# u's transfers on one queue, the second folding in another layer, weights and joins placed later

## The edit

Blocks 2 to 6 of u are regrouped by SyncE's queue alone (eight transfers there, none from ScalarE's); blocks 0, 1 and 7 stay with four on each. The folding of the second pooling layer's weights moves from stage 0 to stage 2, with its 10 pieces in the ring, its loads, its evictions and its half of the scale vector. In tile 0 the copies of the first two blocks' weights go ahead of the transfers, those of z and o behind the last read of `vt`. The output weights, and the reload of x in tiles 1 and 2, wait for the last convolution. At tile boundaries the final norm's strips and joins come later, the second join in the next stage. The last stores are made in quarters.

```diff
-FOLD_AT = {(3, 0): ((0, 0), (0, 1)), (3, 1): ((0, 2),), (3, 2): ((0, 3),),
-           (4, 0): ((0, 4), (0, 5)), (4, 1): ((0, 6),), (4, 2): ((0, 7),),
-           (6, 1): ((1, 0), (1, 1)), (6, 2): ((1, 2),), (7, 0): ((1, 3), (1, 4)), (7, 1): ((1, 5),),
-           (7, 2): ((1, 6), (1, 7))}
+FOLD_AT = {(3, 0): (0, 1), (3, 1): (2,), (3, 2): (3,), (4, 0): (4, 5), (4, 1): (6,), (4, 2): (7,)}
+def mine(e):
+    return 4 if e in (0, 1, 7) else 8
+def folds(g, e, c):
+    return [(g // 2, k) for k in FOLD_AT.get((e, c), ())] if g in (0, 2) else []
...
-                if g == 0 and e in (2, 6):
-                    f = e // 4
+                if g in (0, 2) and e == 2:
                     for i in range(10):
-                        _piece((g, "F", f, i), ("w", w_fold(f, i)), ("fold", f, 7, 1))
+                        _piece((g, "F", j, i), ("w", w_fold(j, i)), ("fold", j, 7, 1))
...
@@ tensor_program
+                                if (c, e) == (0, 0):
+                                    join(t - 1, 4, 1)
...
-                            if (c, e) == (2, 1):
+                            if (c, e) == (2, 2):
                                 strips(t, 4, 0)
-                            if (c, e) == (2, 3):
+                            if (c, e) == (2, 5):
                                 join(t, 4, 0)
-                            if (c, e) == (2, 5):
-                                strips(t, 4, 1)
                             if (c, e) == (2, 7):
-                                join(t, 4, 1)
+                                strips(t, 4, 1)
...
@@ scalar_program: shuffle_u and its call
-                for gr in range(4, 8):
+                for gr in range(mine(e), 8):
...
-                        shuffle_u(g, e)
+                        if e == 7:
+                            shuffle_u(g, e)
...
@@ gpsimd_program
-                        for i in range(10):
-                            load(0, "F", 1, i)
...
+                        if g == 2:
+                            for i in range(10):
+                                load(g, "F", 1, i)
+                            load_ab(g, 3)
                         load_ab(g, 4)
-                        load_ab(g, 5)
+                        if g > 2:
+                            load_ab(g, 5)
...
-                    for e in range(4):
-                        load(g, "O", e)
+                    q.wait_ge(m_conv, 8 * n + 8)
                     if L == 0 and t:
                         reload_x(t, 0, 0)
                         reload_x(t, 0, 1)
-                    for e in range(4, NQ):
+                    for e in range(NQ):
                         load(g, "O", e)
...
@@ sync_program
-                for gr in range(4):
+                for gr in range(mine(e)):
...
+                    if t == 0:
+                        for e in range(2):
+                            keep(g, "A", e, 1)
+                            keep(g, "A", e, 0)
                     shuffle_u(g, 0)
                     shuffle_u(g, 1)
...
+                        if t == 0:
+                            keep(g, "A", e, 1)
+                            keep(g, "A", e, 0)
                         shuffle_u(g, e)
-                        if t == 0:
-                            for ee in ((0, 1, 2) if e == 2 else (e,)):
-                                keep(g, "A", ee, 1)
-                                keep(g, "A", ee, 0)
                         if e > 2:
                             read_v(g, e - 2)
                     for e in range(6, 8):
                         write_v(g, e)
-                        if t == 0:
-                            for ee in range(4 * e - 24, 4 * e - 20):
-                                keep(g, "Z", ee)
                         read_v(g, e)
                     if t == 0:
-                        for e in range(NQ):
-                            keep(g, "O", e)
+                        for kind in "ZO":
+                            for e in range(NQ):
+                                keep(g, kind, e)
...
```

More of the change, by code:

```diff
@@ L151, in _make_ring @@
                     _ring(WIDE if (e, c) == (2, 0) else SMALL, "a", g, e, c)
[L152 to L155, removed]
+                    for j, k in folds(g, e, c):
+                        for h in range(2):
+                            _ring(SMALL, "fold", j, k, h)
         else:
@@ L310, in build_program @@
         uT = vreg[:].rearrange("r (b c) -> r b c", b=NB)
-        scr = vreg[:, 5 * TT:5 * TT + 4096].bitcast(F32)
+        scr = vreg[:, 5 * TT:5 * TT + 2048].bitcast(F32)
         stage = slot[3][:].rearrange("r k n -> r (k n)").rearrange("r (i h c) -> r i h c", i=4, h=2)
@@ L339, in build_program @@
         d_o = [[sem(f"d_o{c}_{i}") for i in range(2)] for c in range(3)]
-        d_ol = [[sem(f"d_ol{c}_{i}") for i in range(2)] for c in range(3)]
+        d_ol = [[sem(f"d_ol{c}_{i}") for i in range(4)] for c in range(3)]
         d_uph = [sem(f"d_uph{i}") for i in range(2)]
@@ L505, in fold @@
                     for i in range(10):
-                        weights(0, "F", j, i)
+                        weights(2 * j, "F", j, i)
                 for h in range(2):
@@ L637, in tensor_program @@
                             proj_ab(g, e, c)
-                            if g == 0:
-                                for fj, fk in FOLD_AT.get((e, c), ()):
-                                    fold(fj, fk)
+                            for fj, fk in folds(g, e, c):
+                                fold(fj, fk)
                             if (e, c) in STAT_AB:
@@ L754, in silu_z @@
                 lo = lo_out(t, L, c)
-                if g == 0 and c == 0 and e == 0:
+                if g in (0, 2) and c == 0 and e == 0:
                     for i in range(4):
-                        q.wait_ge(d_st[i], 64)
+                        q.wait_ge(d_st[i], 32 * (g // 2 + 1))
                 q.wait_ge(m_p, PLACE[("z", g, c, e)] + 1)
@@ L858, in scalar_program @@
                     elif L == 0:
-                        for e in range(NQ):
-                            square_x(t - 1, 4, 2, e)
+                        high(t - 1, 4, 1)
                     for c in range(3):
@@ L880, in scalar_program @@
                             else:
+                                if (c, e) == (0, 0):
+                                    root(t - 1, 4, 1)
+                                    for k in range(NQ):
+                                        square_x(t - 1, 4, 2, k)
                                 if (c, e) == (0, 1):
@@ L891, in scalar_program @@
                         tanh_b(g, e, 0)
-                        if g == 0:
-                            for fj, fk in FOLD_AT.get((e, 0), ()):
-                                fold_out(fj, fk)
+                        for fj, fk in folds(g, e, 0):
+                            fold_out(fj, fk)
                         if e == 3:
@@ L899, in scalar_program @@
                         tanh_b(g, e, 1)
-                        if g == 0:
-                            for fj, fk in FOLD_AT.get((e, 1), ()):
-                                fold_out(fj, fk)
+                        for fj, fk in folds(g, e, 1):
+                            fold_out(fj, fk)
                         if nxt:
@@ L909, in scalar_program @@
                                 head(g, e)
-                        shuffle_u(g, e)
-                        if g == 0:
-                            for fj, fk in FOLD_AT.get((e, 2), ()):
-                                fold_out(fj, fk)
+                        if e == 7:
+                            shuffle_u(g, e)
+                        for fj, fk in folds(g, e, 2):
+                            fold_out(fj, fk)
                     ys = [(c, e) for c in range(3) for e in range(NQ)]
@@ L975, in scalar_program @@
                             square_x(t, 4, c, e)
-                        high(t, 4, c)
-                        root(t, 4, c)
+                        if c == 0 or not nxt:
+                            high(t, 4, c)
+                            root(t, 4, c)
             for e in range(NQ):
@@ L1031, in evict_fold @@
             def evict_fold(j, k):
-                if (j, k) == (0, 0):
-                    q.wait_ge(d_sc, 16)
+                if k == 0:
+                    q.wait_ge(d_sc, 16 * (j + 1))
                 if 8 * j + k >= 4:
@@ L1121, in vector_program @@
                         norm(0, 0, 0)
+                    elif L == 0:
+                        low(t - 1, 4, 1)
                     for c in range(3):
@@ L1155, in vector_program @@
                                 norm(t - 1, 4, 2, range(0, 4))
-                            if g == 0:
-                                for fj, fk in FOLD_AT.get((e, c), ()):
-                                    evict_fold(fj, fk)
+                            for fj, fk in folds(g, e, c):
+                                evict_fold(fj, fk)
                             if (e, c) in CONV_AB and CONV_AB[(e, c)][1] == 1:
```

(39 more changed lines are left out.)

13 lines of the change are left out of this document (5 added, 8 removed).

## What the kernel has to compute

```python
def conformer_conv_branch(h, w_in, dw, dw_b, ln_g, ln_b, w_out):      # layers 0 and 2
    a, b, z = split(h @ w_in, 3)
    u = a * sigmoid(b)
    u = causal_depthwise_conv(u, dw, 31 taps) + dw_b
    u = silu(layernorm(u, ln_g, ln_b)) * silu(z)
    return u @ w_out

def multiscale_pool_branch(h, w_in, w_grp, b_grp, scale, w_out):      # layers 1 and 3
    u, z = split(h @ w_in, 2)
    for g, w in enumerate((2, 4, 8, 16)):
        outs.append((causal_mean(u[g], w) - u[g]) @ w_grp[g])
    y = (concat(outs) + b_grp) * scale
    return (y * silu(z)) @ w_out

for i in range(4):
    h = h + mixer_i(rmsnorm(h, norm_g[i]))
return rmsnorm(h, final_g)
```

## Where the time went without the edit

| What | Before |
|---|---|
| median time | 1981.99 us |
| profiled execution, its own time | 1985.83 us |
| its span, slowest core | 1984.3 us |
| spans of the 8 cores | 1961.4 to 1984.3 us |
| TensorE matmul busy | 1815.6 us, 92% |
| VectorE, ScalarE, GpSimd busy | 886.0, 818.8, 569.8 us |
| DMA moved | 233.09 MB, mean 117 GB/s |
| TensorE's waits for ScalarE's squares, longest | 27.1 us in all, 19.8 us at the start |
| stages g = 0, 1, 2, 3 | about 0-257, 257-419, 419-571, 571-728 us |

### One profiled run, no edit

The page is one execution under the profiler, slowest core; times in us unless marked ns, Lnnn a source line. Parts: engine busy times, 40 slices in busy tenths (PEclk is TensorE's granted clock), DMA queues, the critical chain, the costliest instruction groups (busy, mean ns, idle before and its releaser), DMA issues.

```text
span 1984.3 us, 38239 instructions; the slowest of 8 cores (1961.4 to 1984.3 us)
## 1 busy us (share of the span) xinstructions
PE 1815.6 (92%) x13522; PEld 919.1 (46%) x13693; DVE 886.0 (45%) x1398; ACT 818.8 (41%) x1396; POOL 569.8 (29%) x510
## 2 busy tenths in 40 slices
PE   3595799998989989999999999998999999999996
PEld 1253344554444545544554544454544454544453
DVE  2243272452363365265254365256337235327335
ACT  4121363342365353364343266434246334236433
POOL 4132252004353103552112542210535200425100
PEclk9798999999999999999999999999999999999998
DMA  9589935438965325841123542122872112541202
GB/s 215 113 158 186 194 85 108 91 50 170 191 195 107 92 95 156 244 166 43 49 73 81 158 141 83 48 93 67 235 256 83 46 49 50 145 130 49 60 27 117
DMA packets 196233, 233.09 MB, mean 117 GB/s; under 512 B 131696, under 2 KB 142064, under 8 KB 192080
## 3 DMA queue, kind: packets, MB, share of 16 engines
q0 software_dynamic: 39888, 116.56, 24.3%
q1 hardware_dynamic: 124160, 101.32, 19.3%
q10 hardware_dynamic: 32000, 12.74, 3.1%
HBM read 179.90 MB, written 63.08 MB: 122 GB/s over the span
## 4 chain that ended last, share of the span: by engine, by line
PE 71%; DMA 12%; DVE 8%; issue 4%; ACT 2%; SPq 2%; ACTq 1%; another core or an unknown queue 0%; POOL 0%; DVEq 0%; POOLq 0%
PE ps L434 20%; PE ps L601 17%; PE ps L525 16%; PE ps L543 10%; DMA vt<-phases 8%; PE ps L456 3%; DVE slot L999 3%; PE ps L579 2%; DVE x L1108 1%; DVE x L999 1%; PE ps L414 1%; DMA vreg<-vt 1%; DMA wbf<-wr 1%; DMA phases<-phases 1%; DVE tmp L1083 1%
## 5 line engine op out<-in xcount | busy, mean ns | idle before, releaser
L434 PE MATMUL ps<-slot,wr 128*128 128x512 bf16 (+3 forms) x2242 | 472.5, 364 | 37.6 <-DMA wr<-w 15.8
L525 PE MATMUL ps<-slot,wr 128*128 128x512 bf16 (+4 forms) x2252 | 478.7, 361 | 25.1 <-ACT slot L764 19.9
L434 PEld LDWEIGHTS ps<-slot,wr 128*128 128x128 bf16 x2304 | 220.8, 99 | 262.9 <-issue 54.2
L1250 POOL TENSOR_TENSOR cw<-band,prm_sb 128x2560 bf16<-128x2560 f32 x48 | 226.2, 4717 | 404.8 <-PE ps L456 178.7
L525 PEld LDWEIGHTS ps<-slot,wr 128*128 128x128 bf16 x2304 | 217.9, 99 | 215.6 <-issue 33.4
L764 ACT ACTIVATE slot<-ps 128x512 bf16<-128x512 f32 (+4 forms) x288 | 157.1, 551 | 282.1 <-PE ps L525 251.3
L1108 DVE TENSOR_TENSOR x<-x,ps 128x512 f32<-128x512 f32 (+1 forms) x288 | 176.5, 625 | 155.8 <-PE ps L601 155.3
L543 PE MATMUL ps<-wr,slot 128*128 128x512 bf16 (+1 forms) x1032 | 235.4, 379 | 6.6 <-DVE slot L999 5.7
L1013 DVE SCALAR_TENSOR_TENSOR phases<-tmp,ps 128x512 bf16<-128x512 f32 (+2 forms) x144 | 91.2, 636 | 332.4 <-PE ps L434 198.2
L601 PE MATMUL ps<-slot,wr 128*128 128x512 bf16 (+2 forms) x1136 | 231.1, 362 | 7.7 <-DVE hl L989 6.8
L601 PE MATMUL ps<-vreg,wr 128*128 128x512 bf16 (+3 forms) x1152 | 229.3, 357 | 9.2 <-DVE x L1108 5.3
(11 more groups left out here) (70 smaller groups left out, 1235.2 us busy)
## 6 DMA issues: line engine op xcount, KB each, us to landing
wr<-wbf POOLq DMA_DIRECT2D x192, 256.0 KB, 3.7
wr<-w POOLq DMA_DIRECT2D x116, 256.0 KB, 9.2
wbf<-wr SPq DMA_DIRECT2D x96, 256.0 KB, 7.2
wr<-wps POOLq DMA_DIRECT2D x48, 256.0 KB, 4.0
vt<-phases SPq DMA_DIRECT2D x32, 352.0 KB, 3.7
vreg<-vt SPq DMA_DIRECT2D x32, 352.0 KB, 5.1
x<-x POOLq DMA_DIRECT2D x8, 1024.0 KB, 15.0
band<-band SPq DMA_DIRECT2D x48, 160.0 KB, 5.6
```

Of the source, the lines that this page charges most:

```text
L434: mm = q.matmul(out=o[:, lo:N[c]], lhsT=wr[:, w, k * 128:k * 128 + 128], rhs=hn(g, c)[:, k, lo:], start=(k == 0), stop=(k == NQ - 1))
L525: mm = q.matmul(out=o[:, lo:N[c]], lhsT=wr[:, w, k * 128:k * 128 + 128], rhs=hn(g, c)[:, k, lo:], start=(k == 0), stop=(k == NQ - 1))
L1250: q.tensor_tensor(out=cw[w][:].rearrange("r g (c i) -> r g c i", i=P), in0=band[w][:].rearrange("r (g i) -> r g i", i=P).unsqueeze(2) .to_ ...
```

## Expected

TensorE, busy for 92% of the span, was taken as the bound. Layer 0's 40 us - 8 (layer 2) + 7 (joining) + 1 (stores) gave about 40 us, from 1982 to 1942 us; with the clock 1938 us, range 1916 to 1962.

## Measured

The edit saved 0.8% of the run time.

The changed kernel takes 1968.47 us (median of 14 executions; 1957.79 us the lowest), the kernel before on the same chip 1984.7 us. The ratio, which leaves disturbed executions out as the medians do not, is 0.992, 95% interval 0.9893 to 0.9947: about 16 us faster, where 44 us were forecast. In the profiled executions the slowest core went from 1984.3 to 1968.4 us, the mean of the eight cores from 1973.7 to 1953.7 us.

A forecast was written before the change was run, and what follows sets the result against it.

The forecast's parts named there:

- Layer 0, forecast 40 us shorter: Layer 0: pauses and slow restarts of TensorE go, 15 + 12.6 + 5.6 + 2.7 + 4, about 40 us gained.
- the load of the weights waited for a copy queued behind u's transfers: Layer 0, block 3's weights: 15.78 us pause of TensorE; with copies queued ahead, nearly all goes, counted as 15 us.
- the terms of layer 0: Layer 0: 15 us block 3's weights, 12.6 folding weights, 5.6 conv matrix, 2.7 ScalarE wait, 4 slow restarts.
- half of one wait: Layer 0: 5.33 us wait for ScalarE, counted half (2.7 us), as its issues and waits on transfers go.
- 12.6 us of waiting for its weights removed: Layer 0: TensorE's 12.63 us wait for the second folding's weights goes, as they leave the layer.
- 5.6 us for the conv matrix: Layer 0: 5.58 us wait for the conv matrix, whose loads queue behind the second folding's weights, should go too.
- Layer 2, forecast 8 us longer: Layer 2: receives 5 MB of loads, 29 us of transfers at 173 GB/s, partly in free DMA share; charged 8 us net.
- The feared wait of 15 us per block: Layer 2, strongest counter-case: one queue's eight transfers, folding weights, late blocks 6 and 7; kernel near 1990 us; no separate chance.
- moving the joining gives about 7 us: Two tile boundaries: a 4.13 us pause for the joining at each; moving it gains about 7 us with its neighbours.
- The quartered last stores: End of the kernel: storing the last results in quarters gains 1 us.
- the clock would rise with fewer pauses: Whole kernel: fewer pauses raise the clock, so the likeliest time is 1938 us, a little below 1942 us.

## Review

### Why the prediction was right in layer 0 and wrong in the sum

The main cause of the measured gain of 0.8% is that the copies of the weights of a and b go out early: with them alone put back behind u's transfers, the kernel is 0.8% slower than before (ratio 1.008, 1.0032 to 1.0127) instead of faster, while with the second folding alone put back into layer 0 the gain stays (ratio 0.9934, 0.9894 to 0.9974). Why so little is left of the forecast 44 us: layer 0 became 39.3 us shorter on the mean core, as forecast, and 22 us were given back, 15.8 us at the tile boundaries and in the convolution stages of tiles 1 and 2, and 6.4 us in layer 2, which received the second folding.

- Layer 0, forecast 40 us shorter, measured 39.3 us. That the load of the weights waited for a copy queued behind u's transfers was right: with the copies put back late, TensorE stood 16.67 us for block 3's weights again and layer 0 took 12.7 us more (15.6 us against those six of the changed kernel's cores that did not run it at a granted clock of 0.81). A pause of 17.82 us of the same kind then also stood in layer 2, so a part of that kernel's loss exists only because the folding's weights now pass there. Of the 39.3 us, 12.7 are the copies and 15.6 the folding's leaving; the other 11.0 us were not taken apart.
- That the terms of layer 0 add up so well is in part luck. The forecast counted 40 us of pauses and of slow matmuls behind them; TensorE's pauses there, from the first matmul of a and b to the output projection, fell from 53.4 to 22.2 us on the mean of the cores, by 31.2 us, and 8.8 us are matmuls of the folding that left. The waits for ScalarE in layer 0's z fell from 11.3 to 1.1 us, where the forecast counted 2.7 us, half of one wait, and laid them to ScalarE's issues of u's transfers. That cause was wrong: with u split again they stayed at 1.4 us, and with the second folding back they were 7.2 us, for ScalarE's first z waits until the folding's results have been stored (19.43 us of standing still before the change, 19.32 us with the folding back).
- The second folding was counted as 12.6 us of waiting for its weights removed, and 5.6 us for the conv matrix behind them. With the folding back in layer 0 and the copies early, no wait of more than 2.1 us for its weights came back; layer 0 took 15.6 us more, of which 8.8 us are the folding's matmuls and 6.1 us the waits in z, and layer 2 took 15.1 us less, so that the move is close to a wash. The forecast said that no matmul is added, which is true, but left out that 8.8 us of matmuls move along with the weights.
- Layer 2, forecast 8 us longer, measured 6.4 us. The size was near; it is made of some 9 us of relief (146.6 to 137.9 us with the folding out of it) and 15.1 us for the folding. The feared wait of 15 us per block did not come: on the core that ended last, the three waits shown in layer 2 are 3.29, 3.27 and 3.85 us.
- The step that failed first: "moving the joining gives about 7 us". It cost 7.0 us. The forecast took a 4.13 us pause of TensorE for the whole price and did not follow ScalarE's program: the later join puts a tanh between the steps high and root of the second chunk, which brought two more table loads of 1.28 us per boundary and put off the third chunk's squares, for which the next strips then waited 3.00 us. The 4.13 us pause shrank only to 2.53 us, a wait of 1.46 us for the second chunk's squares grew to 3.11 us, and the matmuls behind these waits ran slower. With the joins alone put back, the stretch from the first of these strips to the last join took 40.5 us as before instead of 44.7 us.
- The step that was missing: the sum had no term for what u's single queue and the later output weights and x do in tiles 1 and 2. With these two parts and the joins put back, the two convolution stages took 141.4 and 141.9 us (before 141.5 and 141.6 us, changed 152.6 and 150.7 us), 8.5 us beyond the joins. In the changed kernel's trace the wait for the last convolution starts x's reload together with the last block's write, which took 21.46 us to land, and z's third chunk waited 5.92 us. u's queue alone was worth nothing (152.3 and 151.0 us with the split back), and the output weights and x early alone 2.5 us in these two stages. A likely reason that they need each other: with the weights and x early, x was asked for 4.7 us behind z's first matmul when u was split and 7.7 and 7.0 us behind it when u stood on one queue, as the last conv matrix ahead of x waits for a transfer queued behind u's eight. Which of the two weighs how much in the 8.5 us stays open.
- The quartered last stores, forecast at 1 us, gave 0.9 us: from the end of the last matmul to the end of the span it is 9.6 us on the mean of the cores before and 8.7 us after, and 8.7 us in each of the six further kernels that keep the quarters.
- The forecast went from 40 to 44 us because the clock would rise with fewer pauses. It did not: the mean granted clock was 0.973 before and 0.965 after on the slowest core, 0.976 and 0.977 on the mean of the eight.
- In sum: 44 us forecast, 20.0 us gained by the span of the mean core, 15.9 us by the slowest. 14 us went with the sign of the joins (7 gained against 7.0 lost), 8.5 us with the missing term and 4 us with the clock, against some 3 us from a smaller loss in layer 2 and from the last convolution stage. The other 4.1 us are the distance of the slowest core from the mean: core 2 ended last, and its layer 0 took 192 us where cores 4 to 7 took 173 to 178 us, at a granted clock of 0.81.

### What to carry to other kernels

Before moving a step of a chain on to a later place to fill one engine's pause, write down what the other engines' programs then hold between its parts: a function of another table between two steps costs table loads (here two of 1.28 us), and every later step of that chain moves too. Work moved between layers takes its matmuls with it: count both layers in full, or run the move alone. A queue's first blocked entry sets when a slot of a ring comes free, so put copies that free slots ahead of entries that wait for compute (here the late copies cost TensorE a pause of 16.67 us).

### What the runs showed of the hardware that was not expected

In the profiled execution of the changed kernel two cores of one die ran layer 0 at a granted clock that is neither of the two levels. Windows of cores 0 and 2 (length, busy us of PE, PEld, DVE, ACT, POOL, then clock, DMA share, GB/s):

```profile
76.00:200.00 124.00, 111.34 (x1185) 59.75 (x1184) 44.94 (x78) 38.91 (x64) 44.24 (x31) 0.97 0.86 177
...
76.00:200.00 124.00, 118.99 (x1164) 61.65 (x1172) 39.38 (x72) 32.21 (x53) 40.14 (x28) 0.80 0.79 157
```

Core 2's matmuls take 4.11 us where core 0's take 3.40 us (16 of 128x480), evenly, so this is not a mixture of 1.2 and 2.4 GHz. On cores 2 and 3 the clock fell at about 69 us and stayed at 0.81 until about 231 us, but for two short stretches at 0.5 on core 2; cores 0 and 1 of the same die kept 0.97 on the mean of the window. Before it fell, TensorE had run without a long pause since 58 us, and so it had on core 0, which kept its clock. The same stretch, from about 70 to 230 us at 0.81, stands on one pair of neighbouring cores in the profiled executions of three further kernels: with the joins alone put back (cores 6 and 7), with u's transfers alone split again (0 and 1), and with both of these and the early output weights and x put back (4 and 5). In 6 of the 11 executions of the changed kernel from which the ratio 0.992 is taken a pair of neighbouring cores (in one of them both pairs of a die) has a mean clock of 0.962 to 0.971 beside 0.975 to 0.985 on the others; these executions took 1970.0 us on the mean, the other five 1961.4 us. The kernel before shows such a pair in 3 of 21, the changed kernel with its copies put back late in 1 of 7, and the five kernels in which the copies stay early and another part is put back in 15 of 31. So it goes with the early copies, by these counts; whether the missing pause of layer 0 brings it about was not tried by itself, and stays open.

The Trainium skill, page "TensorE: Matmul & The Clock Gate", section "Seeing it yourself", tells of a limiter that takes a whole die to 13/16 of the clock (81.2%). The 0.81 agrees with that figure; that it takes the whole die does not agree with these windows, where two cores of four had it.
